# A hybrid trunk layer with 64 experts: a seventh place for expert weights, and gating moved ahead of the scatter

**Profiler page.** One profiled execution on the slowest core, in us unless ns is written; L12 is line 12 of the kernel. 1 busy time (PEld: TensorE's weight loads), 2 busy tenths in 40 slices (PEclk: granted clock), 3 DMA queues, 4 the chain that ended last, 5 costly groups with the idle time before them and its releaser, 6 DMA issues.

```text
span 902.1 us, 11471 instructions
## 1 busy us (share of the span) xinstructions
PE 875.3 (97%) x4211; PEld 451.5 (50%) x4211; DVE 478.6 (53%) x1047; ACT 166.6 (18%) x345; POOL 62.0 (7%) x78
## 2 busy tenths in 40 slices
PE   8999999999999999999999999999999999899994
PEld 6874446767655447644444444434444444344332
DVE  3645398936795946434344443445454544435466
ACT  4131012020000044121211212112121212112122
POOL 1020100000000000100000000000000000000001
PEclk9999999999999999999999999999999999999998
DMA  9998433421675847389999999999999999999951
GB/s 332 389 369 211 147 126 132 185 70 70 249 278 203 356 161 293 85 347 420 419 410 418 419 417 420 414 415 416 420 419 419 419 421 420 418 420 419 417 242 72
DMA packets 63194, 285.90 MB, mean 317 GB/s; under 512 B 6552, under 2 KB 6608, under 8 KB 38048
## 3 DMA queue, kind: packets, MB, share of 16 engines
q1 hardware_dynamic: 55744, 263.51, 73.6%
q0 software_dynamic: 7392, 21.63, 6.6%
HBM read 286.33 MB, written 3.80 MB: 322 GB/s over the span
## 4 chain that ended last, share of the span: by engine, by line
PE 83%; DMA 12%; DVE 2%; SPq 1%; issue 1%; ACT 1%; DVEq 0%; ACTq 0%
PE bank L1215 22%; PE bank L789 12%; DMA ring<-in_w_exp_up 10%; PE bank L1241 10%; PE bank L782 9%; PE bank L1257 7%; PE bank L1006 5%; PE bank L1053 2%; PE bank L1155 2%; DMA ring<-in_w_in 1%; PE bank L794 1%; PE bank L799 1%; PE bank L1255 1%; PE bank L961 1%; PE bank L959 1%; PE bank L1158 1%
## 5 line engine op out<-in xcount | busy, mean ns | idle before, releaser
L1215 PE MATMUL bank<-ring,QK 128*64 128x512 f32 (+1 forms) x1184 | 226.7, 595 | 5.7 <-DMA ring<-in_w_exp_up 5.5
L2215 DVE TENSOR_TENSOR hT<-bank,hT 128x512 f32<-128x512 f32 x174 | 109.7, 685 | 82.0 <-PE bank L1257 81.1
L1215 PEld LDWEIGHTS bank<-ring,QK 128*64 128x64 f32 (+1 forms) x1184 | 73.1, 129 | 143.3 <-issue 143.3
L1241 PE MATMUL bank<-ring,VG 128*64 128x512 f32 (+1 forms) x592 | 118.5, 604 | 0.0
L2204 DVE SCALAR_TENSOR_TENSOR VG<-VG,cw,bank 128x256 f32<-128x256 f32 x32 | 15.4, 480 | 171.1 <-issue 165.3
L789 PE MATMUL bank<-hT,ring 128*128 128x384 f32 x256 | 86.0, 489 | 0.0
L782 PE MATMUL bank<-ring,hT 128*128 128x512 f32 x192 | 82.7, 593 | 0.0
L1257 PE MATMUL bank<-y_hi,slotT 128*128 128x512 f32 x180 | 81.1, 451 | 1.5 <-DVE VG L2236 1.4
L1609 ACT CAST y_hi<-bank 128x512 fp32r<-128x512 f32 x64 | 34.6, 589 | 211.1 <-PE bank L1257 199.9
L1257 PE MATMUL bank<-y_lo,slotT 128*128 128x512 f32 x180 | 71.1, 395 | 0.0
L1241 PEld LDWEIGHTS bank<-ring,VG 128*64 128x64 f32 (+1 forms) x592 | 33.7, 130 | 68.0 <-issue 67.9
(11 more groups left out here) (430 smaller groups left out, 911.1 us busy)
## 6 DMA issues: line engine op xcount, KB each, us to landing
ring<-in_w_exp_gate SPq DMA_DIRECT2D x64, 1024.0 KB
ring<-in_w_exp_up SPq DMA_DIRECT2D x64, 1024.0 KB
ring<-in_w_exp_down SPq DMA_DIRECT2D x64, 1024.0 KB, 14.2
ring<-in_w_ada SPq DMA_DIRECT2D x12, 2048.0 KB, 12.0
ring<-in_w_in SPq DMA_DIRECT2D x9, 2048.0 KB, 17.9
ring<-in_w_out SPq DMA_DIRECT2D x2, 2048.0 KB, 10.3
ring<-in_w_in SPq DMA_DIRECT2D x2, 1024.0 KB, 17.1
ring<-in_w_four_out SPq DMA_DIRECT2D x4, 512.0 KB, 18.4
```

Source lines behind the costliest of these rows:

```text
L1215: ins = mm(ps[0][rows, :], xT[:, k, rows], expert(2 * s + n)[0][:, k, :, :], start=(k == 0), stop=(k == KC - 1))
L1241: ins = mm(ps[2 + h][rows, :], hidT[:, j, rows], expert(2 * s + n)[1][:, j, h * 512:(h + 1) * 512], start=(j == 0), stop=(j == 1))
L2215: v.tensor_tensor(into, o, into, ALU.add).then_inc(sem("summed"), 1)
```

**Starting point.**

| what | us |
|---|---|
| median of 3 runs (lowest to highest) | 903.54 (902.87 to 905.47) |
| the profiled execution: its own time | 904.02 |
| the profiled execution: its span | 902.1 |
| PE busy | 875.3 (97%) |
| DVE, ACT, POOL busy | 478.6, 166.6, 62.0 |
| share of the last-ending chain: PE; DMA; DVE | 83%; 12%; 2% |
| HBM read | 286.33 MB, 322 GB/s over the span |

**Reference program.**

```python
h = _rmsnorm(x, norm2_g) * (1.0 + sc2) + sh2
x = x + g2 * _moe(h, ...)            # g2: one row of 1024 for context tokens, one for latent tokens
# _moe: each token goes to 8 of 64 experts, with weights that sum to 2.5, and to a shared expert
hid = silu(t @ we_g[e]) * (t @ we_u[e])        # 1024 -> 256, twice
routed = sum over its experts of combine * (hid @ we_d[e])   # 256 -> 1024
y = _rmsnorm(x, final_norm_g)        # the last step, for every token
```

**Patch.** It has five parts.

1. **A seventh place.** `spare` lies over `U` and over tile 0 of `x`, which now stands behind `U`. A pair's weights are three units of one place (gate and up of expert 0; gate and up of expert 1; both downs). Units take the seven places in turn, and each waits for the unit that held its place before (`held_by`, `home_of`, `pair_freed`). Units from 90 on (pairs 30 and 31) go back to six places. The rank table and one one-hot buffer move out of `U` into the constants.
2. **Parking and reload.** Tile 0 of x is written to DRAM (`x0_rows`) ahead of the loads of pair 2, and read back in pair 31, between its gate/up and its down weights. The two rows of g2 are loaded there too, and no longer by POOL after `mix21`.
3. **Gates per slot.** For pairs 30 and 31 POOL gathers, for each of the 128 slots, the g2 row of its token (`gather_gates`). DVE multiplies the pair's output by it (`remainder_gated`), ACT rounds the product, and so the last scatter can be added to x without a product.
4. **The end.** `last_sums` is six additions on DVE. ACT squares halves of tiles, the low ones as soon as they are formed, and takes the root straight from the sum of squares with the low half's share as its bias (`base_3`). `residual(1)` moves behind the last hidden rows.
5. **The start.** The first `row_1_copy` stands ahead of the first `fold_odd`.

```diff
+PARTS = 3
+HOMES = (3, 4, 5, 2, 0, 1, 6)
+SIX_FROM = 3 * (LAST - 2)
+def held_by(u):
+    return u - (6 if u >= SIX_FROM else 7)
+def home_of(u):
+    return HOMES[(held_by(u) if u >= SIX_FROM else u) % 7]
...
+        def pair_freed(eng, u):
+            p, part = divmod(held_by(u), PARTS)
+            if part == 2:
+                eng.wait_ge(sem("down_done"), 2 * (p + 1))
+            else:
+                eng.wait_ge(sem("gate_up_done"), p + 1)
...
+            sp.wait_ge(sem("x1_ready"), 1)
+            sp.dma_start(x0_rows, x[:, 0, :]).then_inc(sem("x0_parked"), 16)
             sp.wait_ge(sem("order_ready"), 1)
             for p in range(2, PAIRS):
-                sp.wait_ge(sem("gate_up_done"), p - 1)
                 for n in range(2):
-                    load_gate_up(sp, e[n] * P, 2 * s + n, f"gate_up_slot{s}")
+                    if p == 2 and n == 0:
+                        sp.wait_ge(sem("x0_parked"), 16)
+                        computed(sp, "h2T01")
+                    else:
+                        pair_freed(sp, PARTS * p + n)
+                    load_gate_up(sp, e[n] * P, p, n, f"gate_up_in{p % 3}")
+                if p == PAIRS - 1:
+                    sp.dma_start(x[:, 0, :], x0_rows).then_inc(sem("x0_back"), 16)
+                    sp.wait_ge(sem("g2_stored"), 16)
+                    sp.dma_start(g2_rows.rearrange("p c n -> p (c n)"), src).then_inc(sem("g2_rows_in"), 16)
+                pair_freed(sp, PARTS * p + 2)
+                for n in range(2):
+                    load_down(sp, e[n] * P, p, n, f"down_in{p % 3}")
-                sp.wait_ge(sem("down_done"), 2 * (p - 1))
-                for n in range(2):
-                    load_down(sp, e[n] * P, 2 * s + n, f"down_slot{s}")
...
+            def gather_gates(p):
+                pool.wait_ge(sem("gate_up_done"), p)
+                pool.indirect_dma_start(slot_gate[p], None, mod_rows[MOD_AT["g2"], :, :], bass.IndirectOffsetOnAxis(idx[:, n:n + 1], 0),
+                                        bounds_check=1, oob_is_err=False).then_inc(sem("gates_in"), 16)
...
+            def remainder_gated(p):
+                dve.wait_ge(sem("gates_in"), 16 * (j + 1))
+                for h in range(2):
+                    dve.wait_ge(sem("down_done"), 2 * p + h + 1)
+                    v.tensor_tensor(y_gated[h], ps[2 + h][:, :], slot_gate[p][:, cut], ALU.mult).then_inc(sem("y_gated"), 1)
+                for h in range(2):
+                    dve.wait_ge(sem("hi_ready"), 2 * p + h + 1)
+                    v.tensor_tensor(y_lo[:, cut], y_gated[h], y_hi[:, cut], ALU.subtract).then_inc(sem("lo_ready"), 1)
...
             def residual(t):
                 if t == 0:
+                    dve.wait_ge(sem("x0_back"), 16)
+                    dve.wait_ge(sem("g2_rows_in"), 16)
...
-                    v.tensor_tensor(into, ps[LAST_BANKS[n]][:, :], gate[t][:, cut], ALU.mult).then_inc(sem("summed"), 2)
-                    if h:
-                        v.tensor_tensor(x[:, t, cut], x[:, t, cut], into, ALU.add).then_inc(sem(high), 1)
+                    v.tensor_tensor(x[:, t, cut], ps[LAST_BANKS[n]][:, :], x[:, t, cut], ALU.add).then_inc(sem(high if h else low), 1)
...
+            row_1_copy("sc1", 0)
             dve.wait_ge(sem("win0_low"), 16)
             fold_odd(0, 0, 4)
-            row_1_copy("sc1", 0)
```

More of the change, by code:

```diff
@@ L35 @@
 NEXT = LAST % 2
-NEXT_HALF = (LAST + 1) % 2
 AHEAD = (4, 5, 6, 7)
@@ L476, in further_rounds, with load_gate_up @@
                     body(q)
-        def load_gate_up(sp, row, e, landed):
-            w = ring[:, e * EXPERT:(e + 1) * EXPERT]
+        def load_gate_up(sp, row, p, n, landed):
+            w = unit(PARTS * p + n)
             src = (lambda a: a[row:row + P, :]) if isinstance(row, int) else (lambda a: a[bass.ds(row, P), :])
@@ L560, in _ @@
-            for n in (0, 1):
-                ahead(n, 2, w_ed, "down_slot1")
+            sp.wait_ge(sem("g2_weighed"), 2)
+            for n in range(2):
+                load_gate_up(sp, AHEAD[n] * P, 0, n, "gate_up_in0")
+            for n in range(2):
+                load_down(sp, AHEAD[n] * P, 0, n, "down_in0")
             sp.wait_ge(sem("g2_weighed"), 4)
-            ahead(3, 1, w_eu, "gate_up_slot0")
-            ahead(3, 2, w_ed, "down_slot0")
+            load_gate_up(sp, AHEAD[2] * P, 1, 0, "gate_up_in1")
@@ L565, in _ @@
             computed(sp, "mix20")
-            ahead(2, 0, w_eg, "gate_up_slot0")
-            ahead(2, 1, w_eu, "gate_up_slot0")
+            load_gate_up(sp, AHEAD[3] * P, 1, 1, "gate_up_in1")
             computed(sp, "mix21")
-            ahead(2, 2, w_ed, "down_slot0")
-            ahead(3, 0, w_eg, "gate_up_slot0")
+            for n in range(2):
+                load_down(sp, AHEAD[2 + n] * P, 1, n, "down_in1")
+            sp.wait_ge(sem("x1_ready"), 1)
+            sp.dma_start(x0_rows, x[:, 0, :]).then_inc(sem("x0_parked"), 16)
@@ L2288, in _ @@
                 if last:
+                    residual(1)
                     residual(2)
@@ L2291, in _, with base, last_sums @@
                     sums(p - 1, FREE_FIRST if p - 1 < PAIRS - 3 else IN_ORDER)
-                remainder(p)
-            def last_sums(high):
+                if p in slot_gate:
+                    remainder_gated(p)
+                else:
+                    remainder(p)
+            def base():
+                dve.wait_ge(sem("ssq3"), TT)
+                v.tensor_scalar(base_3, ssq_low, 1.0 / D, EPS, ALU.mult, ALU.add).then_inc(sem("base_ready"), 1)
+            def last_sums(low, high):
                 dve.wait_ge(sem("x_formed"), TT)
@@ L2356, in _ @@
             dve.wait_ge(sem("fin_in"), 16)
-            variance(0)
-            variance(1)
-            final_norm(0)
-            variance(2)
-            final_norm(1)
-            final_norm(2)
+            for t in range(TT):
+                final_norm(t)
 _INS = ["x_prompt", "x_sample", "state_ret_fwd", "state_ret_bwd", "c", "c_ctx", "w_ada", "b_ada", "norm1_g", "norm2_g",
```

179 lines of the change are left out of this document (97 added, 82 removed).

**Effect.** Run time went down by 0.65%.

The changed kernel takes **897.84 us** (median of 6 runs, 896.40 to 900.72), the kernel before 904.07 (6 runs, 902.13 to 905.47): a ratio of 0.9935, 95% interval 0.9922 to 0.9948. The forecast was 897.5, in a range of 894.3 to 901.6.

What follows compares the result with a forecast made beforehand. PE was taken as bound by late weights from a full DMA queue, then a DVE tail; −3.5 − 2.4 − 0.1 = −6.0 took own time from 904.02 to 898.0, forecast as a median of 897.5 us, range 894.3 to 901.6.

Steps and rivals of the forecast that it cites:

- The seventh place: Weight stream: pair 2's first load goes early to a free place, and the stream keeps one place's lead, 5.0 us.
- The gathers: Two gate gathers, 512 KB each, push in ahead of pairs 30 and 31's gate/up weights, costing 1.25 us each.
- PE's gain up to pair 31: PE through pair 31: fewer waits for weights, six waits of 5.5 us at most to win; taken as 3.5 us.
- Waits under 2.5 us: Sign to look for: PE's waits for weights under 2.5 us in total, and none before pair 28.
- Between: Pair 31 to the last downs: reloads arrive in time, cost nothing; past the late bound each us costs a us.
- The end: Tail after the last down product: fewer products and POOL additions, −2.4 us, bounds −1.2 and −3.0.
- The 1.5 us that PE starts later: Tail: PE's last scatter starts 1.5 us later, since DVE does both products first.
- the gap before the first norm: Tail: time between the last addition and the first norm shrinks from 0.54 to some 0.25 us.
- The start: Kernel start: row copy of 0.68 us ahead of the fold, taken as −0.1 us, between −0.7 and +0.7.
- The lead lasted: Answers the rival that the seventh place's lead does not last: 899.8 to 903, say 901.5 us; chance 0.20.
- The rows of g2 did not come slowly: Answers the rival that g2 row loads are slow, 10.8 us per 1024 KB: 912 us; chance 0.10.
- The bytes did not cost less: Answers the rival that added bytes cost less than their share: 895.5 to 894 us; chance 0.10.

Runs made afterwards that it cites:

- e9: Changed kernel with pair 2's first load still early, but every later unit waiting for the unit six before it, as before the change: 902.35 us.
- e2: Changed kernel with the seventh place kept, but SP's first load of pair 2 also waiting for pair 0's gate/up, as before the change: 900.60 us.
- e3: Changed kernel with the end written as before the change; seventh place, reloads and the two gate gathers kept, the gathered gates unused: 901.11 us.
- e4: e3 without the two gathers of gates: 897.87 us.
- e1: The changed kernel run again unaltered, as control: 897.62 us.
- e6: Changed kernel with each gate gather behind the next token gather and held until the down product of the pair before is done: 895.33 us.
- e10: Changed kernel with the two reloads (tile 0 of x, rows of g2) behind pair 31's down weights instead of ahead of them: 902.65 us.
- e12: Changed kernel with the first row copy behind the first fold again, as before the change: 897.77 us.
- e8: Changed kernel with gate gathers held until their own pair's gate/up, DVE's last products, differences and additions interleaved, and the table of rounds read earlier: 896.32 us.
- e11: e8 with ACT's first root, and so its table load, moved ahead of the last casts: 895.40 us.

**Why the prediction was right, and where it was not.**

- **The seventh place: the size nearly right, the credit in the wrong place.** The step read: the first load goes to a free place early, "every later load still waits for the same events as before, but one unit earlier in the stream, so the stream keeps these 5.0 us". Measured 5.3 to 6.7 us, or up to 1.7 less. But the early load by itself gives 1.4 at most and ends at the time of before (e9); the place without it gives 4.2 (e2); and with the new rule the early load is worth 3.0 us between the medians, not the 5.0 that the stream was to keep. "One unit earlier" can be read as the new rule, but no part of the 5.0 was priced for it. It is this earlier wait of two units in three that fills the holes at 390 to 405 us when the load is not early. The prediction read the earlier trace rows as one hole to be filled once, and did not look at the next stretches, where the old rule starves the queue again. That both together give about what one place holds, 5.0 us, may be luck; no run tests it.
- **The gathers: dearer.** Predicted two times 1.25 us by their bytes; 2.7 by their share of the engines, 3.2 between e3 and e4. That they push in ahead of the weights was right. Here a rule of the Trainium skill bears on the mechanism: by DMA: Bandwidth & Descriptors (Queues, rings and completion order) an engine takes its queues in turn, packet by packet. The trace agrees as far as it goes, with 9.9 and 8.9 us against 22.2.
- **PE's gain up to pair 31, 3.5.** The total less the end, 6.2 − 2.75, leaves 3.5 (3.0 by e1's medians). Without gathers it is the whole 5.5 of the earlier trace rows: e4, whose end takes the 32.0 us of before, is 5.5 faster than before, though its profile still has 0.8 us of waits. The lead, larger than thought, paid for gathers that were dearer than thought; that the two meet at 3.5 is luck. What was missed is that this step could be had in full: a gather of pair 30's gates issued 7 us later, counted from pair 29's gate/up (15.1 us behind its start in e6, 8.0 in e1), leaves PE's waits at pairs 30 and 31 at 0.53 us together in e6, where e4, without it, has 0.31.
- **Waits under 2.5 us: wrong.** They were 4.7 and 3.1 in the two profiles, 2.6 and 2.5 of it at pairs 30 and 31.
- **Between: right, and as close as said.** The reload landed 1.1 us late for DVE in e1, and in the first profile, where PE came later, it was in time; the hidden rows waited for it in neither. The price behind that point, a us for each us, was right too (e10).
- **The end, −2.4: measured −2.75**, the same to 0.1 us in every profile with the unaltered end. The 1.5 us that PE starts later came as 1.41, the gap before the first norm as 0.22 for 0.25; the additions ended 6.40 us behind the last down product (885.14 to 891.54), for 6.7 in the working.
- **The start, −0.1: not settled.** The rows show 0.28 us that PE lost there before and not in the change; e12, whose PE came later, lost nothing either with the old order.
- **The rivals.** The lead lasted, by the new rule and the early load together. The rows of g2 did not come slowly: 9.9 and 8.9 us to landing for a gather of gates, 8.6 for one of tokens in the same stretch. The bytes did not cost less.

So the sum of 6.0 is met by 6.2 (5.7 in e1), with one term right in part for another reason. And two of the five parts, the gated end and the gathers that it needs, cancel each other: e4 does without both and takes the same time.

**What to carry to other kernels.**

A ring with one place more is worth what its rule of waiting is worth: follow the first ten or so loads one by one, event by event, before and after; a hole that is filled at the front comes back behind it if the next load waits for the same event as ever. A transfer that is small beside the stream is priced by where it cuts in: the same 512 KB ahead of a weight that PE waits for costs a us and more, and seven us later little. And a shorter end has to be set against what it makes others fetch while the queue is full.

**What the runs showed of the hardware.**

- **The clock.** In 11 of the 14 profiles PE ran at the lower clock in one or two stretches ahead of its last product, in places that differ between executions of one kernel; one such stretch makes a gate/up take 8.77 instead of 7.07 us, or a down 5.35 instead of 3.65 (pair 0's in the kernel before, at 388.56 us). Many stand behind an idle time of PE: the wait for the first constants (1.1 to 2.1 us), 2.58 us at pair 30 in the change, 4.99 in e10. But e12 waited 2.47 us at pair 30, and e3 1.5 us for the constants, and the clock stayed. What decides stays open. A stretch that costs 1.7 us can be a part of why runs of one kernel differ by 2 to 4 us; that is not shown.
- **The table load** took 1.28 us, in the change as in e6, e8 and e11. The Trainium skill (ScalarE: Activation LUTs, What ACT_TABLE_LOAD costs) has the same figure, and adds a drain of 1380 ns to each switch. The trace shows no such time: in the change the last cast ends at 886.55, the load starts 0.30 later and ends at 888.13, and the next activation starts at 888.15.
